# Two-layer hybrid decoder step: the low-rank tile and layer 0's first chunks ahead, the output projections' first activation chunks split under the last unit, residuals read from PSUM

**Profiler page.** One profiled execution on the slowest core, in us unless ns is written; L12 is line 12 of the kernel. 1 busy time (PEld: TensorE's weight loads), 2 busy tenths in 40 slices (PEclk: granted clock), 3 DMA queues, 4 the chain that ended last, 5 costly groups with the idle time before them and its releaser, 6 DMA issues.

```text
span 2184.6 us, 44372 instructions
## 1 busy us (share of the span) xinstructions
PE 2080.9 (95%) x16767; PEld 1841.3 (84%) x16767; DVE 1151.6 (53%) x3629; ACT 616.9 (28%) x793; POOL 201.7 (9%) x319
## 2 busy tenths in 40 slices
PE   6889999999999999899969998999999999998998
PEld 2258898988888888799969998888888888888997
DVE  1442544434454454644462277687777677745332
ACT  1422122121221212322233353323323323323221
POOL 0000101101010110100000011111111111000101
PEclk9989999999999999999989999999999999999999
DMA  9977665566675657343333367898898798763442
GB/s 324 305 224 251 194 196 183 186 193 214 192 215 180 209 181 224 103 117 112 113 139 87 108 193 256 288 296 283 285 308 291 257 311 286 229 201 92 131 133 64
DMA packets 401520, 445.40 MB, mean 204 GB/s; under 512 B 17141, under 2 KB 307279, under 8 KB 399808
## 3 DMA queue, kind: packets, MB, share of 16 engines
q1 hardware_dynamic: 359270, 311.99, 46.3%
q0 software_dynamic: 32288, 122.64, 16.1%
q10 hardware_dynamic: 9810, 8.73, 1.2%
HBM read 416.70 MB, written 26.61 MB: 203 GB/s over the span
## 4 chain that ended last, share of the span: by engine, by line
PE 80%; DVE 9%; ACT 4%; DMA 4%; issue 2%; SPq 0%; DVEq 0%; POOLq 0%; ACTq 0%; POOL 0%
PE pt L558 64%; PE m L558 13%; ACT arena L986 2%; DVE arena L1773 2%; DVE w_lo L1384 2%; ACT w_hi L986 2%; PE m L562 2%; DMA raw<-in_e_w_ada 1%; DMA arena<-in_o_k_norm_g 1%; DMA arena<-in_cache_v 1%; PE pt L562 1%; DVE arena L1943 1%; DMA arena<-in_cache_k 0%; DVE arena L1504 0%; DVE act_lo L1466 0%
## 5 line engine op out<-in xcount | busy, mean ns | idle before, releaser
L558 PE MATMUL pt<-act_hi,w_hi 128*128 128x260 f32 x4384 | 905.9, 288 | 29.1 <-DVE act_lo L1471 11.9
L558 PE MATMUL pt<-act_hi,w_lo 128*128 128x260 f32 x4384 | 887.0, 284 | 0.0
L558 PE MATMUL pt<-act_lo,w_hi 128*128 128x260 f32 x4384 | 885.8, 284 | 0.0
L1384 DVE TENSOR_TENSOR w_lo<-raw,w_hi 128x1024 fp32r<-128x1024 f32 x274 | 335.6, 1225 | 819.1 <-ACT w_hi L986 818.0
L558 PEld LDWEIGHTS pt<-act_hi,w_hi 128*128 128x128 f32 x4384 | 678.5, 190 | 90.9 <-issue 69.5
L558 PEld LDWEIGHTS pt<-act_lo,w_hi 128*128 128x128 f32 x4384 | 680.2, 190 | 0.0
L558 PEld LDWEIGHTS pt<-act_hi,w_lo 128*128 128x128 f32 x4384 | 680.1, 190 | 0.0
L986 ACT ACTIVATE w_hi<-raw 128x1024 fp32r<-128x1024 f32 x274 | 289.9, 1058 | 1104.1 <-PE pt L558 1088.2
L986 ACT ACTIVATE arena<-arena 128x1040 f32<-128x1040 f32 (+8 forms) x191 | 158.1, 837 | 164.4 <-DVE arena L1877 57.7
L1773 DVE CUSTOM_DVE_ANT_0 arena<-arena 128x128 f32<-128x128 f32 x704 | 155.1, 288 | 22.9 <-DMA arena<-in_cache_k 16.7
L558 PE MATMUL m<-raw,cond 128*9 128x512 f32 x768 | 131.2, 641 | 16.5 <-DMA raw<-in_e_w_ada 14.2
(11 more groups left out here) (174 smaller groups left out, 1209.7 us busy)
## 6 DMA issues: line engine op xcount, KB each, us to landing
arena<-in_cache_v SPq DMA_DIRECT2D x128, 512.0 KB, 5.2
raw<-in_o_w_in SPq DMA_DIRECT2D x112, 512.0 KB, 5.7
raw<-in_e_w_in SPq DMA_DIRECT2D x98, 512.0 KB, 4.6
raw<-in_e_w_ada SPq DMA_DIRECT2D x96, 512.0 KB, 5.7
raw<-in_o_w_ada SPq DMA_DIRECT2D x96, 512.0 KB, 5.2
arena<-in_cache_k POOLq DMA_DIRECT2D x88, 512.0 KB, 5.6
raw<-in_cache_k POOLq DMA_DIRECT2D x40, 512.0 KB, 5.6
raw<-in_e_w_out SPq DMA_DIRECT2D x32, 512.0 KB, 3.8
```

Source lines behind the costliest of these rows:

```text
L558: return pe.matmul(out, lhsT, rhs, start=start, stop=stop, skip_group_check=True)
L1384: tt(w_lo[:, b, :], raw[:, sl, :], w_hi[:, b, :].bitcast(F32), ALU.subtract)\
```

**Starting point.**

- median of 3 runs: 2187.14 us (2185.31 to 2188.33)
- the profiled execution's own time: 2186.84 us
- its span: 2184.6 us
- PE busy: 2080.9 us (95%)
- DVE, ACT, POOL busy: 1151.6, 616.9, 201.7 us
- share of PE in the chain of waits: 80%
- mean granted clock of TensorE: 0.982
- DMA share and GB/s in the first 20 us: 0.91, 339
- DMA share and GB/s from 100 to 120 us: 0.90, 334

**Reference program.**

```python
def even_layer(x, c, ...):            # layer 0
    shift, scale, gate = split(silu(c) @ w_ada + b_ada)
    h = rms_norm(x, norm_g) * (1.0 + scale) + shift
    qa, ka, va, ra, ga, qb, kb, vb, gb = split_cols(h @ w_in, EVEN_SIZES)
    log_a = log_sigmoid(ra @ w_a2 + b_a) / GLA_TAU          # ra is 16 columns wide
    oa, ob = gla(...), retention(...)                       # 4 heads each, then norm and silu gate
    return x + gate * (concatenate([oa, ob]) @ w_out)

def odd_layer(x, c, k_past, v_past, ...):   # layer 1
    shift, scale, gate = split(silu(c) @ w_ada + b_ada)
    h = rms_norm(x, norm_g) * (1.0 + scale) + shift
    qc, kc, vc, gc, ud, vd, gd = split_cols(h @ w_in, ODD_SIZES)
    oc = stick_breaking(...) * silu(gc)                     # 8 heads; the samples have 2048 cached tokens
    od = gelu(ud) * spatial_gate(rms_norm(gelu(vd))) * silu(gd)
    return x + gate * (concatenate([oc, od]) @ w_out)
```

**Change tried.** The `ra` weights are loaded first, and the start's order of buffers is shifted by two. x is transposed in group 1 of `ada0` and its sum of squares taken in group 3. Chunks 0 to 11 of `ra` are done between the units of groups 5 to 7; seven chunks of layer 0's first tile come before the last four of `ra`. Under the last unit of layer 0 six chunks of `out0` are split, and under that of layer 1 four of `out1`; there the last pass's last tile takes its two halves in the other order. The first pass of layer 1's `l1b` does its sample sums and first value pages one step later. `residual` reads PSUM itself.

```diff
-SLOTS = {"ada0": [u % 5 for u in range(64)], "ra": [4, 0], ...
+SLOTS = {"ra": [0, 1], "ada0": [(2 + u) % 5 for u in range(64)], ...
+        def half1(i, u):
+            return 1 - u % 2 if isinstance(i, int) and i == 7 and u >= 8 else u % 2
 # sync: loads
-            ada_loads(range(5))
+            for hh in range(2):
+                load_tile("ra", 0, hh, hh, v["e_w_in"], E_RA)
+            ada_loads(range(3))
...
-            ada_loads(range(5, 24))
+            ada_loads(range(3, 24))
...
-            for hh in range(2):
-                load_tile("ra", 0, hh, hh, v["e_w_in"], E_RA)
 # tensor: ada0(g), unit u
+                    if g >= 5 and u >= 4:
+                        k = 4 * g + u - 24
+                        tile_unit("ra", 0, k // 8, k // 8, 0, 0, part=(k % 8, k % 8 + 1))
-                    if g == 2:
+                    if g == 1:
                         x_chunk(2 * u)
                         x_chunk(2 * u + 1)
-                    if g == 4 and u == 3:
+                    if g == 3 and u == 3:
...
-            walk("ra", 0, [TILE], 1, 0, stage=0)
+            tile_unit("l0", 0, 2, 0, 1, 0, part=(0, 7))
+            tile_unit("ra", 0, 1, 1, 0, 0, part=(4, 8))
 # scalar: the end of layer 0, and of layer 1
+            def early():
+                act.wait_ge(s("pe_tile"), tile_no("out0", 0, 0) - 1)
+                for c in range(6):
+                    take(c)
+                yield
...
-            for c in range(4):
-                take(c)
-            go_on(rest)
-            for c in range(4, 8):
-                take(c)
-            go_on(rest)
+            take(6)
+            take(7)
+            go_on(rest)
+            go_on(rest)
+            act.wait_ge(s("pe_tile"), tile_no("out0", 0, 0))
...
+            def early1():
+                act.wait_ge(s("pe_tile"), tile_no("out1", 0, 0) - 1)
+                act.wait_ge(s("gated"), HC - 1)
+                for c in TAKE1[:4]:
+                    take(c)
+                yield
 # vector: norm of layer 0
             ada0(0)
-            ada0(1)
             for c in range(KC):
                 dve.wait_ge(s("xt"), c + 1)
...
-            ada0(2)
+            ada0(1)
...             # sums of squares
+            ada0(2)
             ada0(3)
+            norm(0, 0)
             ada0(4)
-            norm(0, 0)
+            norm(0, 1)
             ada0(5)
-            norm(0, 1)
             norm(0, 2)
             ada0(6)
             ada0(7)
-            lo("ra", 0, 0)
-            lo("ra", 0, 1)
+            lo("l0", 0, 2)
             norm(0, 3)
 # vector: residual
-                yt = tmp[t]
-                step(copy(halves(yt), x))
+                ys = tmp[t][:, T:N]
...
-                stt(y[:, 0:T], yt[:, 0:T], gate[:, 0:1], G[t][:, 0:T], ALU.mult, ALU.add)
-                step(tt(yt[:, T:N], yt[:, T:N], gate[:, 1:9], ALU.mult))
-                return tt(y[:, T:N], yt[:, T:N], G[t][:, T:N], ALU.add)
+                tt(ys, x[:, 1, HALF - NB:HALF], gate[:, 1:9], ALU.mult)
+                step(stt(halves(y), x, gate[:, 0:1], halves(G[t]), ALU.mult, ALU.add))
+                return tt(y[:, T:N], ys, G[t][:, T:N], ALU.add)
```

More of the change, by code:

```diff
@@ L53 @@
 RING = [1, 2, 3, 4]
-SLOTS = {"ada0": [u % 5 for u in range(64)], "ra": [4, 0], "l0": ([1, 2, 3, 4, 0] * 2 + RING) * 2, "out0": RING,
+SLOTS = {"ra": [0, 1], "ada0": [(2 + u) % 5 for u in range(64)], "l0": ([1, 2, 3, 4, 0] * 2 + RING) * 2, "out0": RING,
          "l1a": RING * 2, "l1b": RING * 20, "out1": RING}
@@ L246, in build @@
         phases, stream, slot_of = {}, [], []
-        for name, iters, order in (("ada0", 1, ADA_ORDER), ("ra", 1, [TILE]), ("l0", 8, L0_ORDER),
+        for name, iters, order in (("ra", 1, [TILE]), ("ada0", 1, ADA_ORDER), ("l0", 8, L0_ORDER),
                                    ("out0", 8, OUT_ORDER), ("l1a", 4, L1A_ORDER), ("l1b", 8, L1B_ORDER),
@@ L463, in l1b_load @@
                 col = (O_K, O_V, O_GD, O_U, O_G)[u // 2]
-                load_tile("l1b", i, u, u % 2, v["o_w_in"], i * P + col, (1, 8))
+                load_tile("l1b", i, u, half1(i, u), v["o_w_in"], i * P + col, (1, 8))
             def out1_load(u):
@@ L526, in build, with last_passed @@
         FINE = (22, 23, 26, 27)
-        def last_passed(rest, first, own):
+        def last_passed(rest, first, own, early=None):
             yield
@@ L539, in last_passed @@
                 go_on(own)
+                if n == 2:
+                    go_on(early)
                 yield
@@ L607, in mod_fold, with walk @@
                 last.then_inc(s("mod_col"), 1)
-            def walk(name, i, order, tile0=None, par0=None, stage=None, group=None, late0=0, mix=None, fine=(), begin=0):
+            def walk(name, i, order, tile0=None, par0=None, stage=None, group=None, late0=0, mix=None, fine=(), begin=0,
+                     begun=0):
                 if not begin:
@@ L619, in walk @@
                             pe.wait_ge(s("evac"), tile0 + t - 1 + (late0 if t == 0 else 0))
-                        tile_unit(name, i, u, hh, (par0 + t) % 2, stage if t == 0 else None,
-                                  half=mix if u in fine else None)
+                        tile_unit(name, i, u, half1(i, u) if name == "l1b" else hh, (par0 + t) % 2,
+                                  stage if t == 0 else None, turn_=hh, half=mix if u in fine else None, part=(begun if t == hh == 0 else 0, 8))
                         t += hh
@@ L789, in l0 @@
             def l0(i, mix, fine=()):
-                walk("l0", i, L0_ORDER, i * 6 + T_L0, 1, group=i * 2 + 8, mix=mix, fine=fine)
+                walk("l0", i, L0_ORDER, i * 6 + T_L0, 1, group=i * 2 + 8, mix=mix, fine=fine,
+                     begun=7 if isinstance(i, int) and i == 0 else 0)
                 finish(mix)
@@ L865, in mix1, with sample_sums, pages_of @@
                 first = isinstance(i, int) and i == 0
+                def sample_sums():
+                    pe.wait_ge(s("s_rest"), i + 1)
+                    mm(M[3][:, 256:384], cm["from_key"][:, :], zsa, start=True, stop=False)
+                    pe.wait_ge(s("s_later"), i + 1)
+                    mm(M[3][:, 256:376], ones[:, :], later, start=False, stop=True).then_inc(s("s_sum"), 1)
+                def pages_of(step):
+                    for k in ((), (), (), (), (0,), (1,), (2,), (3,), (4,), (5, 6), (7,))[step] if first else (step - 3,):
+                        value_pages(i, k)
                 yield
                 yield
[L869 to L872, removed]
                 if not first:
+                    sample_sums()
                     pick(i)
@@ L876, in mix1 @@
                 if first:
+                    sample_sums()
                     pe.wait_ge(s("vd_sq"), 4)
                     feature_sum(tmp[4], M[0], M[1][:, 0:8], "vd_ss")
-                value_pages(i, 0)
+                else:
+                    pages_of(3)
                 yield
@@ L891, in mix1 @@
                 tr(M[2][0:NB, P:2 * P], tmp[2][:, T:N]).then_inc(s("p0"), 1)
-                value_pages(i, 1)
+                pages_of(4)
                 yield
@@ L900, in mix1 @@
                 last.then_inc(s("p1"), 1)
-                value_pages(i, 2)
+                pages_of(5)
                 yield
@@ L908, in mix1 @@
                 tr(M[2][0:NB, 384:384 + P], G[1][:, T:N]).then_inc(s("z"), 1)
-                value_pages(i, 3)
+                pages_of(6)
                 yield
-                value_pages(i, 4)
+                pages_of(7)
                 yield
-                value_pages(i, 5)
+                pages_of(8)
                 pe.wait_ge(s("rest"), i + 1)
@@ L923, in mix1 @@
                 yield
-                value_pages(i, 6)
+                pages_of(9)
                 yield
-                value_pages(i, 7)
+                pages_of(10)
                 pe.wait_ge(s("weight"), i + 1)
@@ L995, in hi, with walk @@
                 f(w_hi[:, tile_no(name, i if isinstance(i, int) else 0, u) % 2, :], raw[:, sl, :], ACT.Copy).then_inc(s("split_hi"), 1)
-            def walk(name, i, order, mix=None, ahead=(0, 1), fine=(), evac=None, par0=0, begin=0):
+            def walk(name, i, order, mix=None, ahead=(0, 1), fine=(), evac=None, par0=0, begin=0, early=None):
                 if not begin:
@@ L1004, in walk @@
                         go_on(mix)
+                    if u == 2 * len(order) - 1:
+                        go_on(early)
                     if u in split:
@@ L1048, in _ @@
             act.preload_act_table_set("natural_log_exp_and_others")
+            hi("ra", 0, 0)
+            hi("ra", 0, 1)
             act.wait_ge(s("cond_cols"), 1)
@@ L1065, in _ @@
                 norm(0, part)
-            hi("ra", 0, 0)
-            hi("ra", 0, 1)
+            hi("l0", 0, 2)
             norm(0, 3)
-            walk("ra", 0, [TILE], ahead=(2, 3))
+            hi("l0", 0, 3)
             def decay_gates():
@@ L1143, in _ @@
             rest = rest0(2 * HEADS - 1)
```

(91 more changed lines are left out.)

**Estimate beforehand.** TensorE was taken to bound the whole kernel except at a few seams, four of which the change acts on. The terms 10 + 7 + 0 + 2 + 1.4 summed to 20.4 us, so about 2167 us, range 2161 to 2177.

**Effect.** The kernel needs nearly the same time, 0.41% less.

| | before | after |
|---|---|---|
| median | 2187.25 us (2184.67 to 2195.12, 8 runs) | 2179.97 us (2175.66 to 2182.39, 8 runs) |
| ratio | | 0.9959, 95% interval 0.9948 to 0.9970 |
| span of the profiled execution | 2184.6 us | 2178.6 us |
| granted clock of TensorE | 0.982 | 0.985 |

What follows compares the result with a forecast made beforehand.

Steps and rivals of the forecast that it cites:

- the start: Start: low-rank weights come first, twelve of sixteen chunks go under the DMA; 10 us back of the wait and tile, not 14.
- the end of layer 0: End of layer 0: with six chunks ready, the first unit starts 3.8 us sooner without its middle gap; transposes wait a little: 7 us.
- the end of layer 1: End of layer 1: first four chunks start 4 us sooner, but the fifth waits for the gate and TensorE idles there: 0.
- layer 1's first pass: Layer 1's first pass: of its wait of 2.9 us, 2 us come back.
- the shorter residual: End of `out0` and of the kernel: the residual's copy of 0.70 us leaves the chain twice, 1.4 us.

**Why the prediction was wrong.**

The forecast was 2167 us from five terms: 10 us at the start, 7 at the end of layer 0, 0 at the end of layer 1, 2 in layer 1's first pass and 1.4 for the shorter residual. The kernel took 2179.97 us, 7.3 us under before by the medians. The sign was right, the sum was nearly three times too large, and the time lies outside the range. Two terms failed, and the shortfall of 13 us is theirs: some 7 us in layer 1's first pass (2 us forecast, about 5 us of time lost) and 7 to 8 us in the start; the other terms came out a little over the forecast.

**Layer 1's first pass: forecast a gain of 2 us, was a loss of 7.3 us in the trace and of about 5 us in time. This is the step that failed worst.** The main cause is one step that reads four value pages where there are three page buffers, a term that the forecast's sum does not have. The argument took the wait of 2.9 us ahead of the sample sums as something that a later step takes away, and looked only at that wait. It did not read the step table that came with it: to catch up, one step reads four pages. TensorE reads three and then waits 3.83 us for the load that its own reading of the first of them has allowed. The granted clock was 0.50 in the 5 us from 1390 us and 0.84 in the next 5, and the page and the unit behind the wait take 8.92 us where the old order takes 6.44, so 2.5 us more. (The last 1.0 us of the 7.3 is the reading of two pages that the new order has yet to do at the point where the lead is 9.8 us.)

With the pages dealt out at most three a step, and all else kept, the wait was 0.92 us, the clock stayed at 1.00 and the kernel took 2175.29 us. With the whole pass in its old order it took 2174.94 us. So the pass costs the change 4.7 to 5.0 us of time. That is less than its loss in the trace: the lead of 2.5 us behind the pass is 4.8 us again by the end of layer 1. That the loss came from layer 1 starting earlier, or from all pages coming a step late, is ruled out by the same two runs, which keep the early start of layer 1; the first of them also keeps the pages one or two behind the old order for most of the pass.

The 2 us that were forecast failed by themselves as well: doing the sums a step later brings nothing. At the same point of the work TensorE waits 2.80 us for VectorE's split of the next unit's weights, where it waited 2.91 us for the sums' input, and goes on with the lead that it came with. A wait of 2.07 us for VectorE follows. VectorE was what it waited for in both orders.

**The start: forecast 10 us, was 1.7 us by the ratio and 3.4 by the medians.** That is the start on its own, on the kernel before: 2183.01 beside 2186.42 us (interval of the ratio from 4.4 us to a loss of 0.7). The twelve chunks did go under the DMA. Twelve chunks at 0.73 us are 8.8 us, so that 10 us would have needed the work behind them to start sooner too. It started later: the first chunk behind the last modulation group begins at 135.77 us, before at 132.92. With 0.67 us of waiting for the second unit's split this leaves 5.2 us, and the trace has 5.0. The forecast named two waits that stay, for the norm's last part and for the low-rank tile's end, and took 4 us off for them. What it did not have is what follows from them and what stands ahead of the weights, in three links that the traces show:

- In the kernel before the last weights land at 130.33 us. In the kernel after, the first weights of layer 0 land at 133.33 us; their load lasts 11.02 us and stands behind three loads of per-head scalars of 4 KB each. From 120 to 135 us the DMA engines carry 2321 packets under 512 B and move 3.38 MB. With the three loads put six loads later there are 138 such packets and 4.39 MB, the load lasts 8.8 us, and the first chunk starts 2.6 us sooner, now behind the norm's last part. The Trainium skill, "DMA: Bandwidth & Descriptors", Why small descriptors are slow, has a fixed cost of every packet and of every descriptor, so that short ones waste the engines; this trace agrees with the direction, and gives no cost for one. The kernel before has the same three loads at the same place: I read its rows as the time of the last weights and did not ask what was ahead of them in the queue. How much of the 2.6 us stays to the end the times do not settle (2178.26 us, 1.7 us under the changed kernel).
- The two chunks between the last modulation units hold TensorE for 0.91 us each, so that the last group ends 1.85 us later (its closing matmuls on `c_fold` at 130.15 us, before at 128.30 us). The forecast's sum counted such chunks as free.
- The lead of 5.0 us at 154.54 us shrinks to 2.3 us across four modulation units, which take 4.50 us where they took 1.84. Their load was issued at 148.53 us at the earliest: the ring of five buffers is full until the second unit of the first tile is split, and that split waits for the low-rank tile's last chunk. From 145 to 150 us the DMA share is 0.14, before 0.62. Before, the same load went out at 149.36 us. TensorE came 5 us sooner to weights that came at most 0.8 us sooner. Part of the 4.50 us is at the lower clock (0.76 from 155 to 160 us); with the start alone on the kernel before the clock is 1.00 there and the units still take 3.86 us, so the late weights alone are about 2.0 us. This link is read from the traces and was not tried alone.

A further 1.5 us of the lead goes near 185 us, where the granted clock is 0.89 from 180 to 195 us and 1.00 in the kernel before. That need not be the change's doing: one of the two traces of the unchanged start has the same fall. So part of the start's small number is the yardstick. The last unit of layer 0 starts at 894.88 and 898.39 us in two traces of the unchanged start, and between 892.16 and 893.96 us in four of the changed one, so that its gain by traces lies between 1 and 6 us; only the time of the start alone says that it is at the low end.

**The end of layer 0: forecast 7 us, was 7.7 us, right in mechanism and near in size.** From the last unit to the transposes it is 14.07 us where it was 21.74 us: the first six chunks are split while that unit runs, the wait of 3.77 us for the first chunk is gone and the one of 2.40 us in the middle is down to 0.31 us. The forecast also said that the transposes would wait a little, and they do, 1.19 us. These waits come to 4.7 us of the 7.7. The other 3.0 us are the clock, which was 0.66 and 0.76 in the two windows of 5 us from 905 us on and is 1.00 now; the forecast gave the chunk's time at the full clock and did not name this as a part of its 7 us. Alone on the kernel before, the same step gave 4.8 us of time (1.7 to 7.9); its trace has the same 14.07 us, and then a fall of the clock that takes 1.6 us back.

**The end of layer 1: forecast 0, was 0.3 us, right in mechanism.** The first chunk starts 9.4 us earlier than before, that is 4.5 us by its own merit, since the work arrives 4.8 us sooner. The fifth waits 6.04 us for the gate, where it waited 0.93 us, and starts 5.9 us earlier than before, 1.1 us beyond the lead where under 1 was forecast. Some 15 us later the lead is 5.1 us, 0.3 us more than ahead of the step. The idle time was moved, not taken away, as the forecast said.

**The residual: forecast 1.4 us, was 1.6.** The copy of 0.70 us is gone; the wait for the last sum of squares at the end of `out0` fell from 5.9 to 5.0 us, and at the end of the kernel it is 1.1 us from VectorE's first instruction on the last tile to the transposes, in place of 1.8.

In the two traces the terms are 0.9 us at the start, 7.7, 0.3, a loss of 7.3 and 1.6, together 3.2 us. Of the other 2.8 us of the 6.0 between the spans, 2.3 came back between layer 1's first pass and its end. Why they came back was not tried.

**What to carry to other kernels.**

When a change packs delayed work into one step, count the buffers that the step reads: one more item than there are buffers makes the engine wait for a load that its own reading starts, and here the lower clock on top (3.8 us of waiting, and 2.5 us more for the work behind it). When a wait is to be removed by moving its instruction, look at whether the next instruction waits for the same engine. When work is hidden under a transfer-bound stage, follow the queue behind that stage: which loads stand ahead of the first one needed next, which buffer each waits for, and who frees it; the consumer's early arrival is worth only as much as its supply moves. And take a second trace of the unchanged kernel before a term of a few microseconds is read off one.

**What the runs showed of the hardware.**

- With three loads of 12 KB in all, in packets of a few bytes, in the queue, the DMA engines moved 221 to 230 GB/s on average from 120 to 135 us in the four traces of the changed start, and 293 GB/s with these loads moved away. The 512 KB load behind them landed at 132.8 to 133.6 us, and at 130.3 us without them.
- The start, where DMA is over 0.9 busy, varied by 2.7 us at the first chunk between executions of the same code; the ends of the layers did not: the stretch of 14.07 us came out the same to 0.01 us in five kernels.
- After a wait of 3.83 us the granted clock of TensorE was 0.50 from 1390 to 1395 us and 0.84 in the next 5 us; after one of 0.92 us it stayed at 1.00.
- A `scalar_tensor_tensor` on VectorE that reads PSUM takes 0.75 us for 128x520, as long as the one that read the copy in SBUF took for 128x512 (0.75 us).
